# Joined 512-column products in the feed-forwards, and a reordered opening, mixer start and mixture prelude

## The diff under test

1. The token parts `x_hi` and `x_lo` lie side by side in one buffer. In the feed-forwards one 512-column product of the high weights with both parts takes the place of two 256-column products; the left half of the bank also takes the product with the low weights. A VectorE reduction adds the two halves, and the activation reads the sum from SBUF. With two gates each gate has a PSUM bank of its own.
2. The first weight chunk is loaded in four quarters with a semaphore each, and the copies of its blocks wait for their quarter.
3. In the first product stage VectorE makes seven low weight blocks ahead of the wait for the parameters, and four between the steps of the layer norm.
4. In the mixture's prelude ScalarE runs the columns of the norm ahead of the first two weight copies.

```diff
+    def feed_quarters(self, sp, early):
+
+        self.early = early + [self.loaded[0]]
+        for q, landed in enumerate(self.early):
+            o = slice(q * D, q * D + D)
+            sp.dma_start(self.slot(0)[:, o], self.dram[0, :, o]).then_inc(landed, 16)
+        self.asked = 1
...
-            if self.blocks[b][2] == 0:
+            if self.blocks[b][0] == 0:
+                act.wait_ge(self.stream.early[b], 16)
+            elif self.blocks[b][2] == 0:
                 self.stream.wait(act, self.blocks[b][0])
...
-            return [sbuf(n, [P, DK, TOKENS], F32R, mem=mem) for n in ("x_hi", "x_lo")]
+            both = sbuf("x_both", [P, DK, 2, TOKENS], F32R, mem=mem)
+            return both[:, :, 0, :], both[:, :, 1, :], both
...
-        def layer_norm(dve, step, y, g, b, out, var_ready, rstd_ready):
+        def layer_norm(dve, step, y, g, b, out, var_ready, rstd_ready, between=lambda n: None):
...
             dve.tensor_scalar(spare[:], moments[:, :, 1], LN_EPS, None, ALU.add).then_inc(var_ready, 1)
+            between(0)
             for t in range(TT):
                 last = dve.scalar_tensor_tensor(y[:, t, :], y[:, t, :], moments[:, t, 0:1], g, ALU.subtract, ALU.mult)
             step(last)
+            between(1)
             dve.wait_ge(rstd_ready, 1)
             for t in range(TT):
                 last = dve.scalar_tensor_tensor(out[:, t, :], y[:, t, :], rstd[:, t:t + 1], b, ALU.mult, ALU.add)
+                between(2 + t)
...
                         if b % 2:
                             weights.low(dve, b // 2 + 1)
+                    weights.low(dve, 7)
                     dve.wait_ge(params_loaded, 16)
...
-                            layer_norm(dve, step, v_a, p["ln_g"], p["ln_b"], v_a, var_ready, rstd_ready)
+                            layer_norm(dve, step, v_a, p["ln_g"], p["ln_b"], v_a, var_ready, rstd_ready,
+                                       between=lambda n: weights.low(dve, 13 + n))
...
+                sums = full if gates == 1 else sbuf("sums", [P, 2, 2, TOKENS], mem=mem)
...
-                            out = ps[:, j % 2, g * TOKENS:g * TOKENS + TOKENS]
+                            out = ps[:, up_bank(j, g), :]
...
-                                last = pe.matmul(out, hi[:, o:o + P], x_hi[:, k, :], start=(k == 0), stop=False)
+                                last = pe.matmul(out, hi[:, o:o + P], x_both[:, k, :, :].rearrange("p a n -> p (a n)"),
+                                                 start=(k == 0), stop=(k == DK - 1), skip_group_check=True)
...
-                                pe.matmul(out, hi[:, o:o + P], x_lo[:, k, :], start=False, stop=False)
-                                last = pe.matmul(out, lo[:, o:o + P], x_hi[:, k, :], start=False, stop=(k == DK - 1))
+                                last = pe.matmul(out[:, 0:TOKENS], lo[:, o:o + P], x_hi[:, k, :], start=False, stop=(k == DK - 1),
+                                                 skip_group_check=True)
...
-                        act.wait_ge(up_ready, later(j + 1, i))
-                        if i is not None or j >= 2:
-                            act.wait_ge(hidden_ready, later(j - 1, i))
-                        act.activation(act_out[:, j % 2, :], ps[:, j % 2, 0:TOKENS], act_func).then_inc(acted, 1)
+                        act.wait_ge(summed, later(j + 1, i))
+                        act.activation(act_out[:, j % 2, :], sums[:, j % 2, :] if gates == 1 else sums[:, j % 2, 0, :],
+                                       act_func).then_inc(acted, 1)
...
+                        dve.wait_ge(up_ready, later(j + 1, i))
+                        banks = ps[:, up_bank(j, 0):up_bank(j, 0) + gates, :].rearrange("p g (a n) -> p g n a", a=2)
+                        dve.tensor_reduce(sums[:, b:b + 1, :] if gates == 1 else sums[:, b], banks, AX.X, ALU.add).then_inc(summed, 1)
                         dve.wait_ge(acted, later(j + 1, i))
...
+                    norm.columns(act)
                     up_high_of(0, 0)
                     up_high_of(0, 1)
-                    norm.columns(act)
```

More of the change, by code:

```diff
@@ L260, in __init__ @@
         self.pending = False
+        self.early = []
     def release(self, ins):
@@ L413, in build @@
         loaded = [ctx.enter_context(nc.semaphore(f"chunk_loaded_{i}")) for i in range(RING)]
+        quarter_loaded = [ctx.enter_context(nc.semaphore(f"quarter_loaded_{i}")) for i in range(3)]
         used = ctx.enter_context(nc.semaphore("chunk_used"))
@@ L514, in parts_n @@
                         out = ps[:, 4 + 2 * (at % 2) + t, :]
-                        x_hi, x_lo = (part[:, k, t * P:t * P + P] for part in x_parts)
+                        x_hi, x_lo = (part[:, k, t * P:t * P + P] for part in x_parts[0:2])
                         first = pe.matmul(out, x_hi, hi[:, k % 2, :], start=(k == 0), stop=False, skip_group_check=True)
@@ L690, in _ @@
                 sp.dma_start(cols[:], d["cols"]).then_inc(x_loaded, 16)
+                stream.feed_quarters(sp, quarter_loaded)
                 stream.feed(sp, 0)
@@ L1003, in high @@
                 for b in range(4):
-                    act.activation(self.parts[0][:, 2 * b:2 * b + 2, :].rearrange("p k n -> p (k n)"), ps[:, 4 + b, :],
+                    act.activation(self.parts[0][:, 2 * b:2 * b + 2, :], ps[:, 4 + b, :].rearrange("p (k n) -> p k n", k=2),
                                    ACT.Copy).then_inc(self.high_ready, 1)
@@ L1011, in low @@
                     o = slice(2 * b, 2 * b + 2)
-                    dve.tensor_tensor(self.parts[1][:, o, :].rearrange("p k n -> p (k n)"), ps[:, 4 + b, :],
-                                      self.parts[0][:, o, :].rearrange("p k n -> p (k n)"), ALU.subtract).then_inc(self.ready, 2)
+                    dve.tensor_tensor(self.parts[1][:, o, :], ps[:, 4 + b, :].rearrange("p (k n) -> p k n", k=2),
+                                      self.parts[0][:, o, :], ALU.subtract).then_inc(self.ready, 2)
             def operands(self, dve, weights):
@@ L1127, in feed_forward @@
             with signals("up_ready", "acted", "scaled_ready", "full_ready", "high_ready", "hidden_ready", "down_done",
-                         "up_hi_ready", "up_split", "down_hi_ready", "down_split", "ahead_loaded", *PreNorm.SIGNALS) as (
+                         "up_hi_ready", "up_split", "down_hi_ready", "down_split", "ahead_loaded", "summed", *PreNorm.SIGNALS) as (
                     up_ready, acted, scaled_ready, full_ready, high_ready, hidden_ready, down_done,
-                    up_hi_ready, up_split, down_hi_ready, down_split, ahead_loaded, *norm_sems), \
+                    up_hi_ready, up_split, down_hi_ready, down_split, ahead_loaded, summed, *norm_sems), \
                     buffer("hidden_hi", [P, 2, TOKENS], F32R) as hidden_hi, \
@@ L1135, in feed_forward @@
                     ExitStack() as mem:
-                x_hi, x_lo = x_parts
+                x_hi, _, x_both = x_parts
                 if work is None:
@@ L1150, in raw, with up_bank @@
                     return stream.slot(first + j // per_chunk)[:, o:o + size]
+                def up_bank(j, g):
+                    return j % 2 * gates + g
                 def run(eng, step, n, times=1):
@@ L1300, in step @@
                             ins = dve.tensor_tensor(blocks(full[:, b, :]), blocks(act_out[:, b, :]), scale_by[:, slot, :, j % GROUP, :], ALU.mult)
-                        elif kind == "swiglu":
-                            ins = dve.tensor_tensor(full[:, b, :], act_out[:, b, :], ps[:, b, TOKENS:2 * TOKENS], ALU.mult)
-                        else:
[L1304 to L1307, removed]
+                        else:
+                            ins = dve.tensor_tensor(full[:, b, :], act_out[:, b, :], sums[:, b, 1, :], ALU.mult)
                         ins.then_inc(full_ready, 1)
```

## The computation

```python
def peer_ffn(...):                       # first block
    hid = gelu(einsum('chkd,cd->chk', u_tab[ec], xc))
    return einsum('chk,chkd->cd', gc * hid, v_tab[ec])

def squared_relu_mlp(h, w_up, w_down):   # second block, twice
    ...

def swiglu(t, wg, wu, wd):               # third block
    return (silu(t @ wg) * (t @ wu)) @ wd
```

## Baseline

| what | value |
|---|---|
| median of 3 runs | 3210.19 us |
| profiled execution, span | 3211.4 us |
| TensorE busy, share of the span | 94% |
| VectorE busy, share | 67% |
| ScalarE busy, share | 49% |
| DMA, mean over the span | 202 GB/s |
| the three 256-column products of `up` (L1187, L1190, L1191), each kind x1632 | 459.4, 458.3 and 458.4 us busy |
| low part of a 128x1024 weight block on VectorE (L1278, x160) | 1219 ns |
| a VectorE reduction of 128x512 float32 elements elsewhere (L1077) | 676 ns |

### Its profile

The page is one execution under the profiler, slowest core; times in us unless marked ns, Lnnn a source line. Parts: engine busy times, 40 slices in busy tenths (PEclk is TensorE's granted clock), DMA queues, the critical chain, the costliest instruction groups (busy, mean ns, idle before and its releaser), DMA issues. The chain is left out here.

```text
span 3211.4 us, 49257 instructions
## 1 busy us (share of the span) xinstructions
PE 3030.2 (94%) x19808; PEld 2621.5 (82%) x19808; DVE 2136.6 (67%) x3333; ACT 1576.2 (49%) x2500; POOL 96.4 (3%) x132
## 2 busy tenths in 40 slices
PE   7999999899999999979999899999998789999997
PEld 6897876679999998858978699768987679999997
DVE  5456498766666666376665666756545768888887
ACT  3443313444444444264443544544345358778875
POOL 0000000000000000200000000000000100000000
PEclk9999999999999999989998999999999989999999
DMA  6444488865666554404533254324542058899895
GB/s 263 164 166 161 158 339 354 328 220 206 223 214 209 201 197 171 148 19 155 192 147 131 90 192 165 138 79 159 194 177 105 1 204 334 334 335 329 328 338 198
DMA packets 76688, 647.64 MB, mean 202 GB/s; under 512 B 6088, under 2 KB 31176, under 8 KB 34016
## 3 DMA queue, kind: packets, MB, share of 16 engines
q1 hardware_dynamic: 49440, 620.05, 51.7%
q10 hardware_dynamic: 27072, 25.17, 2.5%
HBM read 631.56 MB, written 13.63 MB: 201 GB/s over the span
## 5 line engine op out<-in xcount | busy, mean ns | idle before, releaser
L1187 PE MATMUL ps<-x_hi,up_hi 128*128 128x256 f32 x1632 | 459.4, 282 | 2.3 <-DVE up_lo L1278 2.0
L1191 PE MATMUL ps<-x_hi,up_lo 128*128 128x256 f32 x1632 | 458.4, 281 | 0.0
L1190 PE MATMUL ps<-x_lo,up_hi 128*128 128x256 f32 x1632 | 458.3, 281 | 0.0
L346 DVE TENSOR_TENSOR weight_lo<-ring,weight_hi 128x1024 fp32r<-128x1024 f32 x236 | 289.6, 1239 | 252.8 <-ACT weight_hi L339 245.2
L1283 DVE TENSOR_TENSOR down_lo<-ring,down_hi 128x1024 fp32r<-128x1024 f32 x182 | 222.9, 1225 | 166.1 <-ACT down_hi L1242 166.1
L339 ACT ACTIVATE weight_hi<-ring 128x1024 fp32r<-128x1024 f32 x236 | 245.3, 1053 | 176.7 <-PE ps L516 107.9
L1187 PEld LDWEIGHTS ps<-x_hi,up_hi 128*128 128x128 f32 x1632 | 309.7, 190 | 10.9 <-DVE up_lo L1278 3.0
L1190 PEld LDWEIGHTS ps<-x_lo,up_hi 128*128 128x128 f32 x1632 | 309.9, 190 | 6.7
L1191 PEld LDWEIGHTS ps<-x_hi,up_lo 128*128 128x128 f32 x1632 | 309.8, 190 | 0.0
L1242 ACT ACTIVATE down_hi<-ring 128x1024 fp32r<-128x1024 f32 x182 | 193.4, 1063 | 231.7 <-PE ps L1212 231.7
L494 PE MATMUL ps<-x_hi,weight_hi 128*128 128x256 f32 x1024 | 292.4, 286 | 6.6 <-DVE weight_lo L346 5.7
(11 more groups left out here) (542 smaller groups left out, 6445.2 us busy)
## 6 DMA issues: line engine op xcount, KB each, us to landing
ring<-in_stream SPq DMA_DIRECT2D x181, 2048.0 KB, 7.7
ring<-in_experts SPq DMA_DIRECT2D x121, 1536.0 KB, 8.6
ring<-in_stream SPq DMA_DIRECT2D x22, 1536.0 KB, 6.3
gates<-kept_gates ACTq DMA_DIRECT2D x12, 1024.0 KB, 8.8
kept_gates<-away_first ACTq DMA_DIRECT2D x8, 768.0 KB, 10.7
kept_gates<-away_last ACTq DMA_DIRECT2D x8, 768.0 KB, 9.3
params_mix<-in_mix SPq DMA_DIRECT2D x1, 3072.0 KB, 22.0
params_ln<-in_ln SPq DMA_DIRECT2D x2, 1024.0 KB, 5.7
```

Of the source, the lines that this page charges most:

```text
L346: dve.tensor_tensor(self.place(self.lo, b), self.raw(b), self.place(self.hi, b), ALU.subtract).then_inc(self.split, 1)
L1187: last = pe.matmul(out, hi[:, o:o + P], x_hi[:, k, :], start=(k == 0), stop=False)
L1190: pe.matmul(out, hi[:, o:o + P], x_lo[:, k, :], start=False, stop=False)
L1191: last = pe.matmul(out, lo[:, o:o + P], x_hi[:, k, :], start=False, stop=(k == DK - 1))
```

## Expected

TensorE was taken to set the time nearly everywhere, waiting longest in the opening. From 3210 us: minus 9 (joins), plus 1 (reduction), minus 10 (opening), minus 3 (mixture's prelude) gives 3189 us, range 3180 to 3201.

## Measured

New time over old: 0.9936, so faster.

The changed kernel takes 3189.61 us (median of 4 runs, 3188.61 to 3190.66); the kernel before took 3209.41 us in the same runs (3208.39 to 3212.88). The ratio is 0.9936, with a 95% interval of 0.9919 to 0.9954: faster by 19.8 us. The profiled execution spans 3187.8 us.

What follows compares the result with a forecast made beforehand.

Steps and rivals of the forecast that it cites:

- feed-forward term: In the feed-forwards: joined products save about 9 us, the added reduction loses about 1 us; 8 us net.
- Matmul durations mislead, and starts are to be counted: In the feed-forwards: matmuls overlap, so distance between starts counts; a join saves about 0.006 us, not 0.17 us.
- 6 ns saved by a join of two 256-column products, 9 us in all: In the feed-forwards: joining two 256-column products into one of 512 saves about 0.006 us; 1632 joins give about 9 us.
- The added VectorE reduction hides behind TensorE's other work: In each feed-forward tile: the 0.7 or 1.3 us reduction stays hidden, as TensorE has 5.5 us of other work.
- The loss at the ends: Where the four feed-forwards begin and end: the added reduction loses about 1 us in all.
- The opening, 10 us by an earlier start and shorter waits of TensorE: Program opening: TensorE starts about 4 us earlier and most of 7 us of later waits goes, about 10 us together.
- Quarters of the first chunk worth about 4 us: Program opening: loading the first chunk in quarters starts TensorE's first kind of product about 4 us earlier.
- The norm's columns ahead of the weight copies before the mixture, 3 us: Before the mixture: ScalarE does the norm's columns before waiting for the expert chunk, so routing begins earlier; 3 us saved.
- The way to a slower kernel, the reduction binding VectorE at 0.3 us a tile: Feed-forward tiles: added hop binds VectorE, 0.3 us over 182 tiles, half the other gains lost, about 3250 us; slower 0.04.

## Afterwards

### Why the total came as forecast although its feed-forward term was nearly twice too large

The main cause of the outcome is the order of VectorE's work in the opening. Low weight parts for TensorE stood behind a wait for parameters that land at about 28 us, and then behind a layer norm. With VectorE's new order alone the kernel took 3199.28 us beside 3211.67 us, and the mixer's gate came at 129.89 us in place of 139.5 us (mean of three traces with the old opening); with the whole opening the kernel took 3196.05 us, with the joined products of the feed-forwards alone 3207.22 us. The total was forecast as 3189 us and is 3189.61 us, but by terms that missed in both directions, so that a good part of the agreement is luck.

- *Matmul durations mislead, and starts are to be counted: right.* The durations, 0.28 and 0.39 us, would have given 0.17 us a join, 277 us over 1632 joins; the joins alone give 4.5 us.
- *6 ns saved by a join of two 256-column products, 9 us in all: this is the term that was mis-sized.* It took both paces from one tile of the expert layer (unrounded, its starts give 5 ns and 8.2 us), the wide pace from `down`, and put nothing for `down` itself. By the starts in the traces the stretch of `up` became shorter by 0.010 us a tile in the expert layer (2.802 to 2.792, 1.3 ns a join), 0.062 us in the squared-ReLU layers (2.872 to 2.810, 7.8 ns a join) and 0.112 us in the SwiGLU (5.752 to 5.640, 7.0 ns a join). In the expert layer a joined product starts its successor after 0.231 us on the mean, hardly less than 2 x 0.117 us, and the low product beside it after 0.118 in place of 0.117 us; in the others the joined product takes 0.235 to 0.236 us, but the narrow ones had taken 0.120 us each. Over their 95, 2 x 31 and 21 tile periods the joins' stretches give 7.2 us. The stretch of `down`, whose instructions did not change, went from 2.744 to 2.734 us in the expert layer (1.0 us won) and from 2.748 to 2.783 us in the squared-ReLU layers (2.2 us lost). So a whole tile became shorter by 0.020 us in the expert layer (5.547 to 5.527), 0.027 us in the squared-ReLU layers (5.620 to 5.593) and 0.113 us in the SwiGLU (8.500 to 8.387), 1.9 + 1.7 + 2.4 = 6.0 us, two thirds of the forecast. These stretches are the same with the joined products alone and without the reduction, and the old ones with VectorE's order alone; so they belong to the joined products with their side-by-side token parts, not to the reduction. Why the paces differ is not settled: in the expert layer the first three of eight joined products take 0.233 to 0.236 us, the others 0.228 us, and the slow ones (869.24 to 870.18 us in one tile) run while ScalarE copies weights and VectorE subtracts (869.01 to 870.23 us); that was seen, not tested. The Trainium skill, "TensorE: Matmul & The Clock Gate", section "Back-to-back issue gap", gives the gap of an isolated warm product as columns / 2.4 + 2.5 ns; an estimate from that page is 2.5 ns a join and 4 us in all. The paces here (0.113 to 0.120 and 0.223 to 0.241 us) lie above that formula's (0.109 and 0.216 us), and by the formula the total would have been 5 us later.
- *The added VectorE reduction hides behind TensorE's other work: right within the loop.* Without the reduction the tile periods stay the same to the nanosecond. The loss at the ends was put at 1 us; it is 0.7 to 0.8 us in each of three of the four feed-forwards, 2.2 us in all, where the chain of the first or last tile is longer than the product that runs meanwhile. So the forecast of 8 us net became 6.0 - 2.2 = 3.8 us by tile periods, 4.5 us by the stages of the traces (the expert layer's stage differs by 2 us between traces) and 4.5 us by the time of the joins alone.
- *The opening, 10 us by an earlier start and shorter waits of TensorE: right in mechanism, short in size.* 11.7 us on the mean of three traces with and three without. The first product starts 3 us earlier and two waits are gone, one of 2.4 to 3.4 us and one of 3.7 us. Left out was that a wait also costs what the lower clock takes behind it: from 45 to 75 us the granted clock was 0.94 in all three traces with the old opening and is 1.00 now; from 28 to 45 us it was 0.90 in one of the three. The Trainium skill, "TensorE: Matmul & The Clock Gate", section "What's actually happening", says that TensorE has the half clock by default and that activity releases it; the trace agrees, 0.94 behind a wait of 3.7 us and 1.00 where there was none.
- *Quarters of the first chunk worth about 4 us: only with the other half.* Alone they won nothing (3212.45 beside 3211.67 us), since the idle time moved to the parameter wait (17.9 us before the first kind of product, as against 17.1). The prediction counted their 4 us as a term and did not say that it hangs on the new order of VectorE's work.
- *The norm's columns ahead of the weight copies before the mixture, 3 us: right.* ScalarE's first copy behind the routing comes 4.1 to 4.4 us earlier, and 3.2 us of it are left at the end on the mean of the traces; alone it won 2.6 to 8.7 us.
- *The way to a slower kernel, the reduction binding VectorE at 0.3 us a tile:* it did not come; VectorE still idles about 1.3 us of a 5.5 us tile.

So +1.7 us of gain in the opening and -3.5 us in the feed-forwards (4.5 in place of 8 us net) partly cancelled, and the total says nothing on the single steps.

### What to carry to other kernels

Before fewer and wider products are planned, read their pace from the starts in a timeline: where narrow ones already run back to back, joining them is worth only the few nanoseconds by which the paces differ, and the new step must find room at the first and last tile too. Measure the whole tile, as products that were not touched can change their pace beside the joined ones. An engine that works in order and feeds the busiest one must not stand at a wait for something that it needs only later; put the feeding work ahead of that wait. Bringing data earlier helps only when the next wait behind it goes as well.

### What the runs showed of the hardware that was not expected

- Three traces with the same opening (the kernel before, the one with the joined products alone, the one with the mixture's prelude alone) differ by 2.1 us at the mixer's gate: TensorE idled 17.1, 16.0 and 15.7 us before its first kind of product, and only in the first did the clock fall from 28 to 45 us (0.90; 1.00 in both others).
- Products of one shape have more than one pace at the full clock: 512 columns start 0.223 to 0.241 us apart, and 256 columns 0.117 us in the expert layer and 0.120 us in the squared-ReLU layers before the change.
- The unchanged `down` products of the squared-ReLU layers slowed down beside the joined ones: those of the high hidden values with the high weights start their successor after 0.236 us, 0.229 us before. The cause is open.
- In every trace the first 7 to 14 products of the program start 0.43 us apart and the later ones 0.23 us, while the profile shows a granted clock of 0.99 or 1.00 from 10 to 28 us.
